# Five matmuls per weight tile instead of six in a two-layer decoder step, and the mean subtracted by VectorE

### What does this kernel compute?

```python
def layer_norm(x, g, b):
    xf = x.astype(jnp.float32)
    mu = jnp.mean(xf, -1, keepdims=True)
    var = jnp.mean(jnp.square(xf - mu), -1, keepdims=True)
    return ((xf - mu) * lax.rsqrt(var + LN_EPS) * g + b).astype(x.dtype)

def post_norm(x, fx, g, b):
    return layer_norm(DEEPNORM_ALPHA * x + fx, g, b)

def swiglu(x, w_in, w_out):
    gate, up = jnp.split(x @ w_in, 2, axis=-1)
    return (jax.nn.silu(gate) * up) @ w_out
...
    for l in range(DEPTH):
        x = post_norm(x, 0.5 * swiglu(x, ffn_w_in[l, 0], ffn_w_out[l, 0]), ln_g[l, 0], ln_b[l, 0])
        if l < N_A_LAYERS:
            h, s = retention_mixer(x, pos, ret_s0[l], ret_w_in[l], ret_w_out[l])
...
            h = diff_mixer(x, pos, k_past, v_past, k_new, v_new, diff_w_q[j], diff_w_o[j],
                           diff_lambda[j], diff_subln_g[j], rel_bias, lambda_init)
        x = post_norm(x, h, ln_g[l, 1], ln_b[l, 1])
        x = post_norm(x, 0.5 * swiglu(x, ffn_w_in[l, 1], ffn_w_out[l, 1]), ln_g[l, 2], ln_b[l, 2])
```

### Which lines change?

The tokens are cut at 346 as well as at 260. Per weight tile there are now five matmuls: high by high and high weight by low activation on tokens 0 to 346, low weight by high activation on each half of 260, and one of 348 columns that takes the high and the low activation of the last 174 tokens side by side into the second bank. Their results lie apart in the banks: two pieces, 86 and 174 columns, have to be added to others. ScalarE copies them to SBUF (FIX), VectorE adds them in place in PSUM, and the reader then reads two pieces, 346 and 174; the residual adds all four pieces itself. In the units that wait for fresh activations, the matmuls with XH come first and wait only for XH. In the layer norm VectorE subtracts the mean in place of GpSimd, and ScalarE squares the mean before it copies it. Some small buffers move, with their waits.

```diff
...
+TA = 346
+TB2 = T - TA
+OV = TA - HALF
...
-            def layer_norm(n):
-                pool.wait_ge(mean_copied, 2 * n + 1)
-                for d in range(KT):
-                    pool.tensor_tensor(X[:, d, :], X[:, d, :], MEAN[:, :], ALU.subtract).then_inc(off_ready, 1)
-
-            layer_norm(0)
...
-        def tile_ps(c, base=0):
-            return PS[:, base + 2 * c:base + 2 * c + 2, 0:HALF]
+        def parts(c, base=0):
+
+            return (PS[:, base + 2 * c, 0:TA], 0, TA), (PS[:, base + 2 * c + 1, OV:HALF], TA, T)
+
+        def rest(c, base=0):
+
+            return (PS[:, base + 2 * c + 1, 0:OV], HALF, TA), (PS[:, base + 2 * c + 1, HALF:HALF + TB2], TA, T)
...
-            def unit(u, r, nk, k0, xh, xl, first, last, free, fresh=None, mid=None, base=0):
-
-
-
+            def unit(u, r, nk, k0, xx, first, last, free, fresh=None, mid=None, base=0):
+
+                def his(c, k):
+                    a, b = PS[:, base + 2 * c, :], PS[:, base + 2 * c + 1, :]
+                    wh, wl = WH[:, r, k, c * P:c * P + P], WL[:, r, k, c * P:c * P + P]
+                    kk, start, stop = k0 + k, first and k == 0, last and k == nk - 1
+                    pe.matmul(a[:, 0:TA], wh, xx[:, 0, kk, 0:TA], start=start, stop=False)
+                    pe.matmul(a[:, 0:HALF], wl, xx[:, 0, kk, 0:HALF], start=False, stop=False)
+                    pe.matmul(b[:, 0:HALF], wl, xx[:, 0, kk, HALF:T], start=start, stop=stop, skip_group_check=True)
+
+                def los(c, k):
+                    a, b = PS[:, base + 2 * c, :], PS[:, base + 2 * c + 1, :]
+                    wh = WH[:, r, k, c * P:c * P + P]
+                    kk, stop = k0 + k, last and k == nk - 1
+                    pe.matmul(a[:, 0:TA], wh, xx[:, 1, kk, 0:TA], start=False, stop=stop)
+                    return pe.matmul(b[:, OV:OV + 2 * TB2].rearrange("p (a c) -> p a c", a=2), wh,
+                                     xx[:, :, kk, TA:T], start=False, stop=stop, skip_group_check=True)
 
                 pe.wait_ge(lo_ready, u + 2)
                 if fresh:
@@ -605,14 +626,12 @@
                         if first and free:
                             pe.wait_ge(free[0][c], free[1])
                     for k in range(nk):
-                        pe.wait_ge(fresh[0], fresh[1] + k + 1)
+                        pe.wait_ge(fresh[0], fresh[2] + k + 1)
                         for c in range(2):
-                            for w, a, n in ((WH, xh, 0), (WH, xl, 1), (WL, xh, 2)):
-                                for h in range(2):
-                                    mm = pe.matmul(PS[:, base + 2 * c + h, 0:HALF], w[:, r, k, c * P:c * P + P],
-                                                   a[:, k0 + k, h * HALF:(h + 1) * HALF],
-                                                   start=(first and k == 0 and n == 0),
-                                                   stop=(last and k == nk - 1 and n == 2))
+                            his(c, k)
+                        pe.wait_ge(fresh[1], fresh[2] + k + 1)
+                        for c in range(2):
+                            mm = los(c, k)
                             if k == nk - 1:
                                 mm.then_inc(half_done, 1)
                     return
@@ -621,20 +640,23 @@
                         near_mean(mid)
                     if first and free:
                         pe.wait_ge(free[0][c], free[1])
+                    a, b = PS[:, base + 2 * c, :], PS[:, base + 2 * c + 1, :]
                     for k in range(nk):
-                        for w, a, n in ((WH, xh, 0), (WH, xl, 1), (WL, xh, 2)):
-                            for h in range(2):
-                                mm = pe.matmul(PS[:, base + 2 * c + h, 0:HALF], w[:, r, k, c * P:c * P + P],
-                                               a[:, k0 + k, h * HALF:(h + 1) * HALF],
-                                               start=(first and k == 0 and n == 0),
-                                               stop=(last and k == nk - 1 and n == 2))
+                        wh, wl = WH[:, r, k, c * P:c * P + P], WL[:, r, k, c * P:c * P + P]
+                        kk, start, stop = k0 + k, first and k == 0, last and k == nk - 1
+                        pe.matmul(a[:, 0:TA], wh, xx[:, 0, kk, 0:TA], start=start, stop=False)
+                        pe.matmul(b[:, 0:HALF], wl, xx[:, 0, kk, HALF:T], start=start, stop=stop, skip_group_check=True)
+                        pe.matmul(a[:, 0:TA], wh, xx[:, 1, kk, 0:TA], start=False, stop=stop)
+                        pe.matmul(a[:, 0:HALF], wl, xx[:, 0, kk, 0:HALF], start=False, stop=stop, skip_group_check=True)
+                        mm = pe.matmul(b[:, OV:OV + 2 * TB2].rearrange("p (a c) -> p a c", a=2), wh,
+                                       xx[:, :, kk, TA:T], start=False, stop=stop, skip_group_check=True)
                     mm.then_inc(half_done, 1)
...
+            def copy_rest(c, half, base=0):
+
+                act.wait_ge(half_done, half)
+                for ps, t0, t1 in rest(c, base):
+                    a = act.activation(FIX[:, c, t0 - HALF:t1 - HALF], ps, ACT.Copy)
+                a.then_inc(rest_copied, 1)
+
             def ffn(n):
                 u0 = UB[f"in{n}"] // 2
 
                 def pair(i):
                     for c in range(2):
-                        act.wait_ge(half_done, i * 4 + (4 * u0 + c + 1))
+                        copy_rest(c, i * 4 + (4 * u0 + c + 1))
+                        act.wait_ge(fixed[c], i * 2 + (FIXED[f"in{n}"] + 1))
 
                         if not (isinstance(i, int) and n == 0):
                             act.wait_ge(h_ready[c], i + 11 * n)
-                        act.activation(halves(SG[:, c, :]), tile_ps(c), ACT.Silu).then_inc(gate_ready[c], 1)
+                        for ps, t0, t1 in parts(c):
+                            a = act.activation(SG[:, c, t0:t1], ps, ACT.Silu)
+                        a.then_inc(gate_ready[c], 1)
                     ahead(i + (u0 + 1), 0)
                     for c in range(2):
+                        copy_rest(c, i * 4 + (4 * u0 + c + 3))
...
             def layer_norm(n, next_units=None):
                 squares(n, 7)
                 act.wait_ge(mean_ready, n + 1)
-                act.activation(halves(MEAN[:, :]), PS[:, 4:6, 0:HALF], ACT.Copy, scale=1.0 / D).then_inc(mean_copied, 1)
                 act.wait_ge(sqa_ready, 6 * n + 6)
                 act.activation(halves(MSQ), PS[:, 4:6, 0:HALF], ACT.Square, scale=1.0 / D).then_inc(mean_copied, 1)
+                act.activation(halves(MEAN[:, :]), PS[:, 4:6, 0:HALF], ACT.Copy, scale=1.0 / D).then_inc(mean_copied, 1)
...
+            def add_rest(i, step, c, first, base=0):
+
+
+                dve.wait_ge(rest_copied, i * (2 * step) + (2 * first + c + 1))
+                for ps, t0, t1 in ((PS[:, base + 2 * c, HALF:TA], 0, OV), (PS[:, base + 2 * c + 1, OV:HALF], OV, HALF)):
+                    a = dve.tensor_tensor(ps, ps, FIX[:, c, t0:t1], ALU.add)
+                a.then_inc(fixed[c], 1)
+
             def residual(n, d, half, scale):
 
-                x = halves(X[:, d, :])
                 dve.wait_ge(half_done, half)
                 if d >= 2:
                     dve.wait_ge(cent_ready, KT * (n + 1))
-                dve.scalar_tensor_tensor(x, tile_ps(d % 2), scale, x, ALU.mult, ALU.add).then_inc(res_done[d % 2], 1)
+                for ps, t0, t1 in parts(d % 2):
+                    x = X[:, d, t0:t1]
+                    dve.scalar_tensor_tensor(x, ps, scale, x, ALU.mult, ALU.add).then_inc(part_done, 1)
+                for m, (ps, t0, t1) in enumerate(rest(d % 2)):
+                    x = X[:, d, t0:t1]
+                    dve.wait_ge(part_done, 2 * KT * n + 2 * d + m + 1)
+                    a = dve.scalar_tensor_tensor(x, ps, scale, x, ALU.mult, ALU.add)
+                a.then_inc(res_done[d % 2], 1)
...
+                def off(d):
+                    dve.tensor_tensor(X[:, d, :], X[:, d, :], MEAN[:, :], ALU.subtract).then_inc(off_ready, 1)
+
+                dve.wait_ge(mean_copied, 2 * n + 1)
                 dve.wait_ge(sqm_done, n + 1)
                 dve.scalar_tensor_tensor(halves(RS[:, :]), PS[:, 6:8, 0:HALF], 1.0 / D, halves(MSQ), ALU.mult, ALU.subtract
                                          ).then_inc(rs_ready, 1)
+                dve.wait_ge(mean_copied, 2 * n + 2)
+                for d in range(3):
+                    off(d)
                 dve.wait_ge(rs_ready, 3 * n + 3)
 
                 for d in range(KT + 1):
@@ -1307,6 +1371,8 @@
                         dve.wait_ge(off_ready, KT * n + d + 1)
                         dve.scalar_tensor_tensor(X[:, d, :], X[:, d, :], LNG[:, n, d:d + 1], RS[:, :],
                                                  ALU.mult, ALU.mult).then_inc(scaled, 1)
+                    if d + 3 < KT:
+                        off(d + 3)
...
+                    fx = FIXED[f"in{n}"]
+                    for c in range(2):
```

(114 more changed lines are left out.)

1 line of the change is left out of this document (removed).

### What does the profiler show before the change?

One profiled execution on the slowest core, in us unless ns is written; L12 is line 12 of the kernel. 1 busy time (PEld: TensorE's weight loads), 2 busy tenths in 40 slices (PEclk: granted clock), 3 DMA queues, 4 the chain that ended last, 5 costly groups with the idle time before them and its releaser, 6 DMA issues.

```text
span 2623.4 us, 45493 instructions
## 1 busy us (share of the span) xinstructions
PE 2458.0 (94%) x19455; PEld 2278.2 (87%) x19455; DVE 1026.0 (39%) x1185; ACT 823.4 (31%) x1031; POOL 145.3 (6%) x199
## 2 busy tenths in 40 slices
PE   8999998999999698999998999998998878999995
PEld 8999998787877398999998999998786468999995
DVE  3233335244343545333334333334125766333243
ACT  4232123344444414222224222223113443322222
POOL 1000002010110101000001000002000001000002
PEclk9999999999999899999999999999999989999998
DMA  5422222262644321222222222222797821222220
GB/s 166 129 90 86 89 89 101 73 213 102 199 139 145 137 97 65 96 85 90 89 89 81 80 96 96 89 89 75 277 349 289 297 99 65 83 94 96 79 94 38
DMA packets 62149, 317.01 MB, mean 121 GB/s; under 512 B 7674, under 2 KB 7722, under 8 KB 40530
## 3 DMA queue, kind: packets, MB, share of 16 engines
q1 hardware_dynamic: 45506, 258.00, 28.2%
q0 software_dynamic: 16528, 57.35, 6.9%
HBM read 287.37 MB, written 27.95 MB: 120 GB/s over the span
## 4 chain that ended last, share of the span: by engine, by line
PE 56%; DVE 5%; ACT 1%; issue 1%; DMA 1%; SPq 1%; POOL 0%; DVEq 0%; ACTq 0%; POOLq 0%
PE PS L627 46%; PE PS L612 6%; DVE X L1308 1%; PE PS L919 1%; PE PS L824 1%; DVE SS L1641 1%; DVE ST L1644 1%; PE PS L675 1%; DMA KPG<-cache_kt 1%; DVE XL L1312 1%; PE PS L882 0%; PE PS L910 0%; SPq L412 0%; PE PS L934 0%; DVE SS L1656 0%
## 5 line engine op out<-in xcount | busy, mean ns | idle before, releaser
L1244 DVE TENSOR_TENSOR WL<-WR,WH 128x2048 fp32r<-128x2048 f32 x184 | 421.5, 2291 | 936.9 <-ACT WH L953 932.0
L627 PE MATMUL PS<-XH,WH 128*128 128x260 f32 x3776 | 763.1, 283 | 1.1 <-DVE HF L1348 0.6
L627 PE MATMUL PS<-XH,WL 128*128 128x260 f32 x3776 | 760.9, 283 | 0.0
L627 PE MATMUL PS<-XL,WH 128*128 128x260 f32 x3776 | 759.6, 283 | 0.0
L627 PEld LDWEIGHTS PS<-XH,WH 128*128 128x128 f32 x3776 | 581.9, 188 | 10.3 <-issue 9.2
L627 PEld LDWEIGHTS PS<-XH,WL 128*128 128x128 f32 x3776 | 582.1, 188 | 0.0
L627 PEld LDWEIGHTS PS<-XL,WH 128*128 128x128 f32 x3776 | 580.6, 188 | 0.0
L953 ACT ACTIVATE WH<-WR 128x2048 fp32r<-128x2048 f32 x184 | 351.1, 1908 | 453.9 <-PE PS L627 313.7
L627 PE MATMUL PS<-HH,WH 128*128 128x260 f32 x1344 | 272.6, 284 | 1.9 <-DVE X L1253 1.9
L627 PE MATMUL PS<-HH,WL 128*128 128x260 f32 x1344 | 270.2, 282 | 0.0
L627 PE MATMUL PS<-HL,WH 128*128 128x260 f32 x1344 | 269.7, 282 | 0.0
(11 more groups left out here) (227 smaller groups left out, 2026.7 us busy)
## 6 DMA issues: line engine op xcount, KB each, us to landing
WR<-w_in SPq DMA_DIRECT2D x88, 1024.0 KB, 4.9
WR<-w_out SPq DMA_DIRECT2D x32, 1024.0 KB, 4.9
WR<-w_ret_in SPq DMA_DIRECT2D x24, 1024.0 KB, 5.0
SB<-state POOLq DMA_DIRECT2D x32, 512.0 KB, 5.4
state_s<-SB POOLq DMA_DIRECT2D x32, 512.0 KB, 7.3
PG<-cache_kt SPq DMA_DIRECT2D x32, 512.0 KB, 5.0
KPG<-cache_kt SPq DMA_DIRECT2D x32, 512.0 KB, 7.6
PG<-cache_v SPq DMA_DIRECT2D x32, 512.0 KB, 5.1
```

The source lines that it names most:

```text
L627: mm = pe.matmul(PS[:, base + 2 * c + h, 0:HALF], w[:, r, k, c * P:c * P + P], a[:, k0 + k, h * HALF:(h + 1) * HALF], start=(first and k = ...
L1244: dve.tensor_tensor(WL[:, r, :, :], WR[:, r, :, :], WH[:, r, :, :].bitcast(F32), ALU.subtract).then_inc(lo_ready, 1)
```

### How long did it take before?

| | |
|---|---|
| median of 3 runs | 2626.66 us (2621.71 to 2629.72) |
| the profiled execution: its time / its span | 2625.21 us / 2623.4 us |
| TensorE busy (matmuls) | 2458.0 us, 94% of the span |
| VectorE busy | 1026.0 us, 39% |
| ScalarE busy | 823.4 us, 31% |
| GpSimd busy | 145.3 us, 6% |
| mean granted clock of TensorE | 0.972 |

### What was predicted before the run?

The prediction took TensorE, busy for 94% of the span, to set the time. It summed 34 (matmuls) + 13 (mean) - 4 (residual) - 10 (releases) = 33 us less: 2594 us, between 2572 and 2620.

### Did it help?

Change in run time: +0.46%.

| | before | after |
|---|---|---|
| median | 2624.4 us (15 runs) | 2635.25 us (15 runs) |
| ratio, with 95% interval | | 1.0046 (1.0034 to 1.0058): 0.5% slower |
| the profiled execution: time / span | 2625.21 / 2623.4 us | 2644.12 / 2642.4 us |
| TensorE busy | 2458.0 us, 19455 matmuls | 2471.7 us, 16575 matmuls |
| VectorE / ScalarE / GpSimd busy | 1026.0 / 823.4 / 145.3 us | 1170.9 / 951.5 / 74.7 us |

The execution that was profiled after lies 9 us above the median of its kernel, so its trace is read for where time goes and not for the total.

The account below looks back on a forecast made before the run.

Parts of the forecast that it names:

- a fixed cost of 0.012 us in each matmul: TensorE's 260-column projection matmuls: five instead of six save one 0.012 us cost in each of 2880 tiles, 34 us.
- The second witness: TensorE's 512-column group: 0.439 us a matmul against 0.427 at two cycles a column, taken to support a fixed cost.
- The mean's subtraction: Layer norm: subtracting on VectorE starts the last weight tile's low part about 2.6 us sooner, 13 us in five norms.
- The last residual: Before the norms: four pieces take about 0.7 us more in each of six norms, a loss of 4 us.
- The releases: Bank releases 1 to 2 us longer; hidden in feed-forward input, 10 us lost in retention, key/value and output stages.
- The slower case that the prediction named: Banks held 3 us in some 20 units outside input stages, wide matmuls saving nothing: about 2678 us; chance slower 0.08.

### Why was the prediction wrong?

The kernel was forecast 33 us faster, at 2594 us, and is 11 us slower: 2635.25 against 2624.4 us, ratio 1.0046 (1.0034 to 1.0058). **The main cause: five matmuls of the same 1560 columns take as long as six, and the work that puts their pieces together lengthens the release of every bank, which costs about 28 us; the mean on VectorE gives about 12 back.** These two leave 16 us, which their intervals do not tell apart from the 11 measured. With the mean left on GpSimd the five matmuls took 2653.14 us, 30 more than before. With the mean alone moved it was 2612.16 us. With the copies, the additions and the extra pieces of the residual left out of the changed kernel it was 2605.93 us, 6 us below the mean alone, with intervals that overlap (0.9923 to 0.9956 and 0.9938 to 0.997).

**The step that failed: "a fixed cost of 0.012 us in each matmul", so 34 us saved.** Matmuls of 260 columns took 0.120 us each, 289 cycles of the full 2.4 GHz. The prediction took the 29 cycles beyond one a column as fixed, so that five matmuls in place of six would save one such cost in each of 2880 weight tiles. They are not: in the changed kernel 346 columns take 0.16 us and 260 take 0.12, 1.11 cycles a column in both. A pause-free stretch of 124 weight tiles took 89.62 us with six matmuls a tile and 89.59 with five: 0.7 us over all tiles, not 34. One size of a matmul can't tell a fixed cost from a rate. The second witness, a group of 512 columns with 0.012 us left over, was of another operand type: its tiles are plain float32, and it took 2.06 cycles a column. That the two leftovers were equal was a coincidence.

It is also not the load by other engines: with VectorE, ScalarE and the DMA queues all but idle, tiles keep the same pace. The window (its length, then busy time of TensorE, its weight loads, VectorE, ScalarE and GpSimd, granted clock, DMA share and GB/s) and its timeline in the changed kernel:

```profile
1683.00:1686.50 3.50, 3.50 (x26) 3.50 (x25) 0.00 (x0) 0.09 (x1) 0.00 (x0) 1.00 0.00 0
```

```profile
1683.26 0.32 PE L611 MATMUL PS<-HX,WH 128*128 128x346 f32 x1
...
1684.70 0.32 PE L611 MATMUL PS<-HX,WH 128*128 128x346 f32 x1
```

Two tiles in 1.44 us, 0.72 each. The Trainium skill ("TensorE: Matmul & The Clock Gate", section "Back-to-back issue gap") gives N/2.4 + 2.5 ns as the gap of a matmul of N columns at the full clock; the estimate from it is 0.111 us for 260 columns and 7 us saved by the change. The trace disagrees: 0.120 us, in proportion to the columns.

**The mean's subtraction: forecast 13 us gained, measured 12 (8 to 16).** Right in size and mechanism. While GpSimd subtracted, VectorE's scalings took 1.78 us; with VectorE subtracting they take 0.75 to 0.76, and the weight's low part starts 20.9 us after the last residual's start and not 23.9. The Trainium skill ("GPSIMD Engine Reference", section "1. Specifications") names SBUF interfaces shared with VectorE, with contention for VectorE instructions of two SBUF inputs; the trace agrees (1.78 us against 0.75).

**The last residual: forecast 0.7 us more in each of six norms, 4 us in all; it took 0.46 us more and cost the norm nothing.** It takes 1.16 us in four pieces against 0.70, but TensorE sums other tiles over the partitions meanwhile: in the norm behind the second feed-forward block it reaches the sum over X 1.91 us after the last output matmul in the change and also with a residual of two pieces, and the next unit starts 8.95 and 8.96 us after that matmul. The forecast added this term without asking what runs beside it.

**Not in the forecast: the order with XH first.** Behind the same norm the first unit's last matmul starts 23.05 us after the last output matmul in the change and 24.26 with the mean alone moved, while VectorE starts the weight's low part alike, 21.29 and 21.26 us after it. These 1.2 us hide a part of the loss; no run tested the order by itself.

**The releases: forecast 10 us, measured about 28.** This is the second step that failed. The prediction saw the longer way but held it hidden in the feed-forward inputs by the 5.8 us in which the unit's other half runs, and counted only the retention, key/value and output stages. Of the 24.2 us by which TensorE's waits for a release rose, 8.7 fell on what those stages wait for (the residual's X, QT and RX), near the 10 forecast; 15.5 fell on SG and HF of the feed-forward inputs, which the forecast put at nothing. It overlooked the two ends of these input stages. After a norm, the first unit takes its rows as they come and both column tiles end together, so nothing covers the release. ScalarE there, in the changed kernel:

```profile
1426.26 0.45 ACT L981 ACTIVATE FIX<-PS 128x86 f32<-128x86 f32 x2 [2.51 <-PE PS L620]
1426.73 1.28 ACT L995 ACT_TABLE_LOAD   x1
```

and TensorE's next unit:

```profile
1428.83 0.40 PE L647 MATMUL PS<-XX,WH 128*128 128x346 f32 x1 [2.29 <-ACT SG L995]
```

1.28 of the 2.29 us is a load of ScalarE's function table. Before, it ran while ScalarE waited for that unit:

```profile
1416.75 1.28 ACT L964 ACT_TABLE_LOAD   x1
```

Now the copies stand ahead of it in ScalarE's queue, and it comes after the matmuls have ended. With the copies and additions left out the load ran in the wait again, and TensorE waited 0.53 us in place of 2.29:

```profile
1406.07 1.28 ACT L988 ACT_TABLE_LOAD   x1
```

The Trainium skill ("ScalarE: Activation LUTs", section "Step-by-step: what each stage is for") says that the compiler places the load right before an activation whose set of functions is not active; the trace agrees: the load is the instruction just before the activation that writes SG in the kernel before, in the changed one and in the one without copies.

The second uncovered place is the end of the inputs, where the output projection waits for the last product HF: 2.07 us instead of 0.98. There the wait costs twice. TensorE's windows across it, before and after:

```profile
1663.21:1664.19 0.98, 0.00 (x0) 0.03 (x1) 0.70 (x1) 0.12 (x1) 0.00 (x0) 1.00 0.00 0
1664.19:1668.00 3.81, 3.81 (x32) 3.81 (x33) 2.15 (x2) 2.33 (x2) 0.00 (x0) 1.00 0.02 4
```

```profile
1670.98:1673.05 2.07, 0.00 (x1) 0.04 (x1) 1.26 (x4) 0.57 (x3) 0.00 (x0) 1.00 0.00 0
1673.05:1676.00 2.95, 2.95 (x14) 2.95 (x15) 1.30 (x2) 2.32 (x2) 0.00 (x0) 0.62 0.00 0
1676.00:1679.00 3.00, 3.00 (x19) 3.00 (x18) 1.70 (x1) 0.00 (x0) 0.00 (x0) 0.80 0.17 27
```

After 0.98 us of idling the granted clock stayed at the full level; after 2.07 us it was at the half level (1.2 GHz) for part of the next 6 us, a mean of 0.62 and then 0.80. The first part of the output projection took 33.38 us here and 31.88 without the copies and additions, where TensorE idled for 1.05 us and kept its clock: 1.5 us, in three of the four blocks. In the first block the same wait of 2.07 us was followed by the full level (1.00) and 31.88 us, so the length of the pause alone does not decide. Together TensorE's waits for a release rose from 6.6 to 30.8 us, and fell to 11.9 with the copies and additions left out. The 9 us that the waits leave of the 28 may be in part that clock (4.5 us in the profiled executions); the rest was not separated.

**The slower case that the prediction named**, about 2678 us with a chance of 0.08, was right in its first half, that the matmuls save nothing, and too dear in its second: it put 60 us on banks held back outside the input stages, where the waits rose by 8.7.

### What carries over to other kernels?

Before a fixed cost is taken from a row, look for a second size of the same kind of instruction: the surplus may be a rate, and then fewer, wider instructions save nothing. A split that leaves partial sums to be added elsewhere puts copies and additions into each release, and these are paid wherever nothing covers the release: here after a stage's first unit and at its last. An instruction put ahead of an activation can also move a table load out of the wait that covered it. And a longer operation costs nothing where another engine works on beside it, as the last residual's four pieces did.

### What did the runs show of the hardware?

float32r matmuls took 0.46 ns a column at the granted clock of 1.0, for 260, 346 and 348 columns alike, 1.11 cycles of 2.4 GHz. At the half level they took one cycle a column. The changed kernel with a granted clock of 0.50:

```profile
412.37:413.74 1.37, 1.37 (x6) 1.37 (x6) 1.37 (x3) 0.73 (x1) 0.00 (x0) 0.50 0.00 0
```

```profile
413.02 0.42 PE L613 MATMUL PS<-XX,WL 128*128 128x260 f32 x1
413.23 0.49 PE L611 MATMUL PS<-XX,WH 128*128 128x346 f32 x1
413.52 0.42 PE L612 MATMUL PS<-XX,WL 128*128 128x260 f32 x1
```

260 columns take 0.21 us (260 / 1.2 GHz is 0.217) and 346 take 0.29 (0.288). What holds the full level to 1.11 cycles a column was not found. Two matmuls of 174 columns in a row cost about 0.11 us each and not the 0.080 of their columns, which made that kernel 7% slower. At a granted clock of 0.50 the pair and the 346 behind it took 0.72 us there, which less 0.29 for the 346 leaves about 0.22 us for each 174: this limit doubled as TensorE's clock halved. From the 0.11 us and 0.46 ns a column, an estimate is that a matmul shorter than some 240 columns gains nothing here; only 174 was measured.
